# Grid attention: value products from high and low parts, and the softmax division moved from the probabilities to the outputs

**Trace summary.** How to read it: one execution, slowest core, us unless ns; L and a number is a source line. 1 busy time by engine, 2 the same in 40 slices (tenths; PEclk the granted TensorE clock), 3 DMA queues, 4 the chain that set the end, 5 groups by cost and what they waited for, 6 DMA issues and landing times.

```text
span 2167.5 us, 26693 instructions
## 1 busy us (share of the span) xinstructions
PE 2085.9 (96%) x10174; PEld 1693.6 (78%) x10174; DVE 1122.1 (52%) x1861; ACT 722.2 (33%) x977; POOL 863.3 (40%) x456
## 2 busy tenths in 40 slices
PE   6999899999999999998999999999999999999998
PEld 5877787876788888875478888887797777888887
DVE  4344566423788896458738676713665653111112
ACT  5343534323323132344633222123244333222221
POOL 2332433722344444423243444443445333444442
PEclk8999999999999999999999999999999999999999
DMA  4322202422455552231045555422333122223322
GB/s 138 108 73 84 68 1 78 156 78 64 152 193 194 179 177 90 98 112 39 1 136 167 185 192 191 139 82 74 98 119 104 34 69 79 93 91 101 103 84 80
DMA packets 225149, 233.14 MB, mean 108 GB/s; under 512 B 4227, under 2 KB 220116, under 8 KB 224924
## 3 DMA queue, kind: packets, MB, share of 16 engines
q1 hardware_dynamic: 224672, 231.70, 32.9%
q10 hardware_dynamic: 380, 0.11, 0.0%
HBM read 229.55 MB, written 2.24 MB: 107 GB/s over the span
## 4 chain that ended last, share of the span: by engine, by line
PE 87%; DVE 7%; ACT 2%; issue 1%; DMA 1%; POOL 1%; ACTq 0%; DVEq 0%
PE ps L1962 21%; PE ps L1964 21%; PE ps L1963 21%; PE ps L2011 7%; PE ps L2016 4%; PE ps L2567 2%; PE ps L2581 1%; PE ps L2118 1%; PE ps L2304 1%; POOL wL L583 1%; DMA raw<-in_w_xkv_dram 1%; PE ps L2235 1%; ACT wH L710 1%; DVE hnL L1255 1%; DVE T L1268 1%
## 5 line engine op out<-in xcount | busy, mean ns | idle before, releaser
L583 POOL TENSOR_TENSOR wL<-raw,wH 128x1024 fp32r<-128x1024 f32 (+2 forms) x322 | 773.7, 2425 | 1153.1 <-ACT wH L710 1147.2
L710 ACT ACTIVATE wH<-raw 128x2048 fp32r<-128x2048 f32 (+2 forms) x161 | 302.6, 1879 | 492.3 <-PE ps L1964 359.8
L1962 PE MATMUL ps<-hnH,wH 128*128 128x512 f32 x1152 | 455.9, 396 | 5.0 <-POOL wL L583 4.2
L1964 PE MATMUL ps<-hnH,wL 128*128 128x512 f32 x1152 | 449.8, 390 | 0.0
L1963 PE MATMUL ps<-hnL,wH 128*128 128x512 f32 x1152 | 449.0, 390 | 0.0
L1588 DVE SCALAR_TENSOR_TENSOR adacc<-adaw,small,adacc 128x256 f32<-128x256 f32 x336 | 273.7, 815 | 12.0
L1962 PE MATMUL ps<-uH,wH 128*128 128x512 f32 x664 | 262.4, 395 | 2.6 <-DVE uL L1253 1.8
L1964 PE MATMUL ps<-uH,wL 128*128 128x512 f32 x664 | 260.4, 392 | 0.0
L1963 PE MATMUL ps<-uL,wH 128*128 128x512 f32 x664 | 259.9, 391 | 0.0
L1962 PEld LDWEIGHTS ps<-hnH,wH 128*128 128x128 f32 x1152 | 217.0, 188 | 50.3 <-issue 6.7
L1964 PEld LDWEIGHTS ps<-hnH,wL 128*128 128x128 f32 x1152 | 216.6, 188 | 46.0
(11 more groups left out here) (386 smaller groups left out, 2988.7 us busy)
## 6 DMA issues: line engine op xcount, KB each, us to landing
raw<-in_ffn_w_dram SPq DMA_DIRECT2D x60, 1024.0 KB, 5.3
adaw<-in_ada_w_dram SPq DMA_DIRECT2D x48, 1024.0 KB, 7.3
raw<-in_w_dram SPq DMA_DIRECT2D x32, 1024.0 KB, 5.4
raw<-in_w_in_dram SPq DMA_DIRECT2D x14, 1024.0 KB, 5.5
raw<-in_od_w_in_dram SPq DMA_DIRECT2D x12, 1024.0 KB, 5.4
raw<-in_w_xkv_dram SPq DMA_DIRECT2D x8, 1024.0 KB, 5.4
raw<-in_ffn_w_dram SPq DMA_DIRECT2D x8, 768.0 KB, 4.2
raw<-in_ev_w_in_dram SPq DMA_DIRECT2D x5, 1024.0 KB, 5.3
```

Source lines behind the costliest of these rows:

```text
L583: nc.gpsimd.tensor_tensor(wL[n % 2][:, k0:k1, 0:c], raw[n % 2][:, k0:k1, 0:c], wH[n % 2][:, k0:k1, 0:c].bitcast(F32), ALU.subtract).then_i ...
L710: nc.scalar.activation(wH[n % 2][:, 0:kc, 0:c], raw[n % 2][:, 0:kc, 0:c], ACT.Copy).then_inc(w_hi, 1)
L1962: nc.tensor.matmul(out_ap, wh, xh, start=first, stop=False)
L1964: return nc.tensor.matmul(out_ap, wl, xh, start=False, stop=last)
```

**Timings so far.**

| what | value |
|---|---|
| median of 3 runs | 2167.8 us (2167.32 to 2170.47) |
| profiled execution, its own time | 2169.23 us |
| its span in the profile | 2167.5 us |
| granted TensorE clock, mean | 0.982 |
| PE busy | 2085.9 us (96%) |
| DVE busy | 1122.1 us (52%) |
| ACT busy | 722.2 us (33%) |
| POOL busy | 863.3 us (40%) |
| grid attention, first reduction of scores to last value product | about 1005.1 to 1081.2 us |

**Task.**

```python
def grid_attention(q, k, v, cos, sin, q_gain, k_gain):
    q = apply_rope(rms_norm(q) * q_gain, cos, sin)
    k = apply_rope(rms_norm(k) * k_gain, cos, sin)
    ...
    def block(q_blk):
        s = jnp.einsum('bkgqd,bksd->bkgqs', q_blk, kt).astype(jnp.float32) * scale
        p = jax.nn.softmax(s, axis=-1).astype(vt.dtype)
        return jnp.einsum('bkgqs,bksd->bkgqd', p, vt)
    ...

def pool_attention_mixer(h, w_in, w_pool, b_pool, pool_scale, q_gain, k_gain, w_out, cos, sin):
    ...
    a = (jnp.einsum('bsgc,gcd->bsgd', pooled, w_pool) + b_pool).reshape(B, S, POOL_DIM) * pool_scale
    att = grid_attention(...)
    return jnp.concatenate([a, att], axis=-1) @ w_out
```

**Modification.** The transposed probabilities, not divided by their sums now, are kept as a high part (ScalarE's copy out of PSUM) and a low part (a VectorE subtraction out of PSUM). The values are kept as a high and a low part as well, with 64 columns of zeros on either side, so that one product of 128 output rows puts a head into its half of the bank and adds zero to the other. A float32 value product becomes three fp32r products. The row sums of all steps are kept; for each pair of heads VectorE takes their reciprocals, GpSimd spreads them, TensorE transposes the result, ScalarE copies it out of PSUM, and VectorE multiplies the output of the pair with it. In ScalarE's stream the order in a step stays: exponential of step s, then copy of step s-3. In VectorE's stream the subtraction of step s-4 stands ahead of the reduction of step s.

```diff
--- before.py
+++ after.py
@@ -121,6 +121,8 @@
 POOL_STEP = (17, 19, 25, 27)
+SUMS_STEP = (11, 21, 29, 35)
+SUMS_BANK = (3, 0, 0, 3)
 OUT_BANK = {"cross": 0, "grid": 1}
@@ -287,7 +289,7 @@
-    pr = [place(f"pr{i}", [P, S], F32, HN + (26624 if i == 3 else 2048 * i))[0] for i in range(PR_RING)]
+    pr = [place(f"pr{i}", [P, S], F32, HN + (22528 if i == 3 else 2048 * i))[0] for i in range(PR_RING)]
     pT = [place(f"pT{i}", [P, TB, S], F32, HN + 6144 + 8192 * i)[0] for i in range(2)]
@@ -332,7 +334,12 @@
     evq = place("evq", [P, 5, S], F32, AR + 8704)[0]
-    evv = place("evv", [P, TB, P], F32, AR + 18944)[0]
+    gpH = [place(f"gpH{i}", [P, TB, S], F32R, HN + 6144 + 8192 * i)[0] for i in range(2)]
+    gpL = [place(f"gpL{i}", [P, TB, S], F32R, o)[0] for i, o in enumerate((HN + 24576, AR + 8704))]
+    gsc = place("gsc", [P, S], F32, AR + 16896)[0]
+    gvp = place("gvp", [P, 2, TB, 5 * 64], F32R, ROFF[1])[0]
+    gout = R[0]
+    gsx = place("gsx", [P, S], F32, AR + 25088)[0]
     evf = R[0]
@@ -433,6 +440,8 @@
         p_done, p_mm = sem("p_done"), sem("p_mm")
+        g_pad, g_pl, g_inv, g_sx, g_bc, g_sc, g_out, v_hi = (
+            sem("g_pad"), sem("g_pl"), sem("g_inv"), sem("g_sx"), sem("g_bc"), sem("g_sc"), sem("g_out"), sem("v_hi"))
@@ -617,12 +626,29 @@
             pool.wait_ge(e_inv, 1)
-            lows(n + 1, AT["ev_out"][0] + 1)
+            lows(n + 1, n + 3)
+            for half in range(2):
+                nc.gpsimd.memset(gvp[:, half, :, 0:64].bitcast(F32), 0.0)
+                nc.gpsimd.memset(gvp[:, half, :, 128:192].bitcast(F32), 0.0)
+                nc.gpsimd.memset(gvp[:, half, :, 256:320].bitcast(F32), 0.0).then_inc(g_pad, 1)
+            lows(n + 3, AT["ev_out"][0] + 1)
             pool.wait_ge(mx_done, ATT["grid"]["step0"] + 10)
+
+            def inverse_sums(o):
+                pool.wait_ge(g_inv, o + 1)
+                if o:
+                    pool.wait_ge(g_bc, o)
+                nc.gpsimd.tensor_copy(gsx.rearrange("p (i h c) -> p i h c", i=TB, h=2),
+                                      hrs[:, 8 * o:8 * o + 8].rearrange("p (h i x) -> p i h x", h=2, x=1).to_broadcast(
+                                          [P, TB, 2, 64])).then_inc(g_sx, 1)
+
+            inverse_sums(0)
             g = 0
             for grp, w in enumerate(WINDOWS):
+                if grp == 3:
+                    inverse_sums(1)
                 pool.wait_ge(blk_taken, TAKEN[BLOCK0[AT["ev_in"][0]] + 7 + grp])
@@ -639,6 +665,9 @@
                 nc.gpsimd.tensor_tensor(pd[:, grp, :], pd[:, grp, :], pu[:, grp, 8:8 + S], ALU.subtract).then_inc(p_done, 1)
+
+            inverse_sums(2)
+            inverse_sums(3)
@@ -788,6 +817,39 @@
                         nc.scalar.activation(uH[:, c["col0"] + o, :], ps[OUT_BANK[kind] + o % 2][:], ACT.Copy).then_inc(op_hi, 1)
+
+            def grid_attention(beside):
+                step0 = ATT["grid"]["step0"]
+                ns = GA_H * TB
+                for s in range(ns + 10):
+                    g = step0 + s
+                    if s < ns:
+                        act.wait_ge(mx_done, g + 1)
+                        act.wait_ge(tp_done, g - PR_RING + 1)
+                        m = g % PR_RING
+                        nc.scalar.activation(pr[m][:], ps[4 + g % 2][:], ACT.Exp, bias=nmax[:, m:m + 1],
+                                             accum_out=hstat[:, s:s + 1]).then_inc(ex_done, 1)
+                    t = s - 3
+                    if 0 <= t < ns:
+                        h, i = t // TB, t % TB
+                        act.wait_ge(tp_done, step0 + t + 1)
+                        if i == 0 and h >= 2:
+                            act.wait_ge(pv_done, ATT["grid"]["pv0"] + h - 1)
+                        nc.scalar.activation(gpH[h % 2][:, :, i * P:(i + 1) * P],
+                                             ps[6 + (step0 + t) % 2][:].rearrange("p (j t) -> p j t", j=TB),
+                                             ACT.Copy).then_inc(pt_done, 1)
+                    if s - 1 in SUMS_STEP:
+                        o = SUMS_STEP.index(s - 1)
+                        act.wait_ge(g_bc, o + 1)
+                        if o:
+                            act.wait_ge(g_out, o)
+                        nc.scalar.activation(gsc[:], ps[SUMS_BANK[o]][:], ACT.Copy).then_inc(g_sc, 1)
+                    if s in beside:
+                        beside[s]()
+                    if s >= 16 and s % 8 == 0:
+                        o = s // 8 - 2
+                        act.wait_ge(g_out, o + 1)
+                        nc.scalar.activation(uH[:, 4 + o, :], gout[:], ACT.Copy).then_inc(op_hi, 1)
@@ -1058,7 +1120,7 @@
-            attention("grid", {2: lambda: queries_high(2), 6: lambda: queries_high(3),
+            grid_attention({2: lambda: queries_high(2), 5: lambda: queries_high(3),
                                **{s + 1: lambda j=j: pool_high(j) for j, s in enumerate(POOL_STEP)}})
@@ -1325,6 +1387,45 @@
+            def grid_attention(beside):
+                step0 = ATT["grid"]["step0"]
+                ns = GA_H * TB
+                for s in range(ns + 10):
+                    t = s - 4
+                    if 0 <= t < ns:
+                        h, i = t // TB, t % TB
+                        dve.wait_ge(pt_done, step0 + t + 1)
+                        if i == 0 and h >= 2:
+                            dve.wait_ge(pv_done, ATT["grid"]["pv0"] + h - 1)
+                        if t == TB:
+                            dve.wait_ge(g_ql, 4)
+                        ts = slice(i * P, (i + 1) * P)
+                        nc.vector.tensor_tensor(gpL[h % 2][:, :, ts], ps[6 + (step0 + t) % 2][:].rearrange("p (j t) -> p j t", j=TB),
+                                                gpH[h % 2][:, :, ts].bitcast(F32), ALU.subtract).then_inc(g_pl, 1)
+                    if s < ns:
+                        g = step0 + s
+                        m = g % PR_RING
+                        dve.wait_ge(sc_done, g + 1)
+                        chain(nc.vector.tensor_reduce(nmraw[:, m:m + 1], ps[4 + g % 2][:], AX, ALU.max))
+                        nc.vector.tensor_scalar(nmax[:, m:m + 1], nmraw[:, m:m + 1], -1.0, None, ALU.mult).then_inc(mx_done, 1)
+                    if s >= 9 and s % 8 == 1 and s < ns + 8:
+                        o = s // 8 - 1
+                        dve.wait_ge(ex_done, step0 + 8 * o + 8)
+                        if o < 4:
+                            nc.vector.reciprocal(hrs[:, 8 * o:8 * o + 8], hstat[:, 8 * o:8 * o + 8]).then_inc(g_inv, 1)
+                    if s in beside:
+                        beside[s]()
+                    if s >= 15 and s % 8 == 7:
+                        o = s // 8 - 1
+                        dve.wait_ge(pv_done, ATT["grid"]["pv0"] + 2 * o + 2)
+                        dve.wait_ge(g_sc, o + 1)
+                        if o:
+                            dve.wait_ge(op_lo, Q0["ev_mix"] + MIX_OUT[o - 1] + 1)
+                        nc.vector.tensor_tensor(gout[:], ps[1 + o % 2][:], gsc[:], ALU.mult).then_inc(g_out, 1)
+                    if s >= 17 and s % 8 == 1:
+                        o = s // 8 - 2
+                        low_op(Q0["ev_mix"] + MIX_OUT[o], uL[:, 4 + o, :], gout[:], uH[:, 4 + o, :])
+
             def fox_attention(beside):
@@ -1694,7 +1795,13 @@
             dve.wait_ge(v_tr, 1)
-            nc.vector.tensor_copy(evv[:], ps[4][:].rearrange("p (a c) -> p a c", a=TB)).then_inc(v_row, 1)
+            def value_part(half):
+                return gvp[:, half, :, 64:320].rearrange("p a (k c) -> p a k c", c=P)[:, :, :, 0:64]
+
+            values_in = ps[4][:].rearrange("p (a k c) -> p a k c", a=TB, k=2)
+            nc.vector.tensor_copy(value_part(0), values_in).then_inc(v_hi, 1)
+            dve.wait_ge(v_hi, 1)
+            nc.vector.tensor_tensor(value_part(1), values_in, value_part(0).bitcast(F32), ALU.subtract).then_inc(v_row, 1)
             take_pool(0)
@@ -1729,7 +1836,7 @@
-            attention("grid", {0: lambda: take_pool(3), 4: lambda: queries_low(2), 8: lambda: queries_low(3),
+            grid_attention({0: lambda: take_pool(3), 4: lambda: queries_low(2), 7: lambda: queries_low(3),
                                **{s + 1: lambda j=j: pool_scaled(j) for j, s in enumerate(POOL_STEP)},
@@ -2140,6 +2247,73 @@
+
+            def grid_attention():
+                step0, pv0, q0 = ATT["grid"]["step0"], ATT["grid"]["pv0"], Q0["ev_mix"]
+                ns = GA_H * TB
+
+                def scores(s):
+                    g, h, i = step0 + s, s // TB, s % TB
+                    if g >= 2:
+                        pe.wait_ge(ex_done, g - 1)
+                    if i == 0 and h % 4 == 0:
+                        pe.wait_ge(g_kl, h // 4 + 1)
+                    if i == 0 and h % 2 == 0:
+                        pe.wait_ge(g_ql, h // 2 + 1)
+                    q, ts = (gqe, gqd)[h % 2][h // 2], slice(i * P, (i + 1) * P)
```

(58 more changed lines are left out.)

**Outcome.** Change in run time: +0.9%.

| what | before | after |
|---|---|---|
| median | 2167.89 us (4 runs, 2167.32 to 2170.47) | 2188.57 us (4 runs, 2186.99 to 2189.53) |
| ratio | | 1.009, 95% interval 1.0077 to 1.0103 |
| span in the profile | 2167.5 us | 2186.6 us |
| first reduction of the grid attention to first product of the output projection | 1005.09 to 1081.19 us: 76.10 us | 1006.96 to 1101.41 us: 94.45 us |
| fifth to last reduction of scores, 27 steps | 60.62 us, 2.25 us each | 76.16 us, 2.82 us each |

The change costs 20.7 us. In the profiled executions the stage of the grid attention grew by 18.35 us, 15.54 us of it in the 27 steps between the fifth and the last reduction.

The account below looks back on a forecast made before the run. TensorE's stream was taken to bound the grid attention before, a VectorE-ScalarE ring after. Ring +18.5 us, value parts +0.7, first steps about -1, tail about -0.5: +17.7 us, carried whole to 2185.5 us, range 2178 to 2195.

Parts of the forecast that it names:

- a ring between VectorE and ScalarE: Grid attention: exponential, copy, subtraction and reduction in series in every step, 18.5 us more over 27 steps; 93% slower.
- The expected gain on TensorE: Value products of the grid attention: three single-pass products shrink TensorE's step by 0.3 us, about 8 us in all.
- The rival named in the prediction: Grid attention: copy and subtraction overlap the reductions, TensorE stays the bound, its 8 us are gained, 2160 us; 4% faster.
- The size of the ring: Grid attention, 27 steps: links of 0.68, 0.63, 0.69 with 0.72 to the next instruction, and 0.90 us; 2.93 us a step, 79.1 us.
- The first steps: First four steps of the grid attention: without division they give back about 1 us.
- The tail: End of the grid attention, behind its steps: gives back about 0.5 us.
- The value parts: VectorE ahead of the grid attention stage: high and low parts of the values add 0.7 us.
- its upper bound: Range's upper end, 2195 us: GpSimd's beside work may stretch the subtractions, and idle time may lower TensorE's clock.

**Why the prediction was right: a ring between VectorE and ScalarE.**

The forecast was 2185.5 us in a range of 2178 to 2195 us; 2188.57 us was measured, 2167.89 us before. Direction and main cause held; three terms of the sum were off and partly cancelled, so that the total came this close is in part luck.

**The main cause, foreseen and shown.** From the fifth of its 32 steps on the changed attention puts four things in series: the exponential of step s-1 (ScalarE), the copy of the transposed probabilities of step s-4 behind it (ScalarE), the subtraction that makes their low part (VectorE), and the reduction of the scores of step s behind that (VectorE), whose maximum the next exponential needs. By start times the links are 0.68 + 0.62 + 0.61 + 0.90 = 2.81 us, and the steps were 2.82 us long where they had been 2.25 us on average. Over the 27 steps from the fifth to the last reduction that is 15.54 us of the 20.7 us. Other orders and added work show it. With the subtraction put behind the reduction, the same instructions took 2166.97 us, no different from before (ratio 0.9995, 0.9982 to 1.0007). With ScalarE's copy put ahead of its exponential instead, they took 2162.14 us. 18.9 us of additional VectorE work in the time in which VectorE waits for the copy lengthened the 27 steps by 1.17 us; the same work put on the ring lengthened them by 15.99 us. A fourth value product, an estimated 7.4 us of TensorE work, lengthened them by 0.93 us and the kernel not at all (2188.08 us). Nor does TensorE's clock set the step: it was 2.81 to 2.82 us long at a granted clock of 0.50 (1070 to 1072 us) as at 1.00 (1075 to 1085 us).

**The expected gain on TensorE.** The prediction put it at 0.3 us a step, about 8 us, and held it lost in the ring's idle time. That is what happened: TensorE was busy 15.2 to 15.8 of 20 us in the attention, where it had been 19.4 to 20. The gain is there once the ring is gone: with ScalarE's copy ahead of its exponential the step is 1.94 us against 2.25 us before, 0.31 us less, and the kernel 0.41% faster than the kernel before measured beside it (0.28% to 0.53%). The prediction had put TensorE's work at 1.8 us a step, a little low: these steps took 1.94 us with TensorE busy 19.29 of 20 us. The rival named in the prediction, no ring and 2160 us, did not come true for the changed kernel; with the copy moved it took 2162.14 us.

**The size of the ring, too large.** 2.93 us a step was forecast, 2.82 us measured, 15.5 us in sum and not 18.5 us. The subtraction itself took 0.69 us as its twin had, but the reduction behind it started 0.61 us after it, not 0.72 us. The trace of before had both figures for the same pair, a subtraction out of PSUM and a reduction behind it, 0.60 us and 0.71 us:

```profile
1038.41 0.68 DVE L1253 TENSOR_TENSOR uL<-ps,uH 128x512 fp32r<-128x512 f32 x1
1039.01 0.68 DVE L1314 TENSOR_REDUCE small<-ps 128x1 f32<-128x512 f32 x1
...
1056.72 0.68 DVE L1253 TENSOR_TENSOR uL<-ps,uH 128x512 fp32r<-128x512 f32 x1
1057.43 0.69 DVE L1314 TENSOR_REDUCE small<-ps 128x1 f32<-128x512 f32 x1
```

The Trainium skill, "VectorE: DVE Perf Modes", section on the TRN2 errata, gives (N + 151) / 0.96 ns for a float32 addition of two tensors of N elements a partition, an estimate of 691 ns for 512; the 0.69 us that the trace records for this subtraction agrees.

**The first steps, wrong sign.** From the first to the fifth reduction the prediction gave back about 1 us, as the divisions go. They took 7.28 us (1006.96 to 1014.24) and not less than the 6.05 us of before, 1.23 us more. The first three intervals did get shorter, by 0.46 us in sum, but in the fifth step VectorE already waits 1.91 us for the first copy, which the prediction left out, and the fourth interval took 3.39 us instead of 1.70 us.

**The tail, wrong sign.** From the last reduction to the first product of the output projection 9.43 us became 11.01 us, 1.58 us more, where 0.5 us less was forecast. Here TensorE is needed again, and it ran slowly: in 1090 to 1097 us its granted clock was 0.52, close to the lower of its two levels, 1.2 GHz, after 5 us in which it was busy 2.68 us; two value products started 0.42 us apart at 1091.15 us, 0.24 us at 1098.88 us. "TensorE: Matmul & The Clock Gate" of the Trainium skill, Part 1, says that a gate sets TensorE's clock by how busy it has been lately; the rows agree. With the ring cut, by the order on VectorE or on ScalarE, the clock was 1.00 over these steps and the tail took 9.56 us and 8.43 us. But the cost is not fixed: with the ring in place and more VectorE work in each step, in its gap or on the ring, the tail took 9.57 us and 9.45 us at a clock of 0.83 and 0.82, against 11.01 us at 0.72. So the idle time that the ring gives TensorE can be paid once more, behind it, by up to about 1.5 us here; that it is paid in every execution is not shown, as each kernel has one profile. The prediction had this as a reason for its upper bound and not as a term of the sum.

**The value parts.** 0.7 us was forecast for the copy turned into a copy and a subtraction ahead of the stage. The two started 0.71 us apart (980.56 and 981.27 us), on the path.

So what failed are sizes and signs of terms of the sum: the ring 3.0 us too large, the first steps 2.2 us and the tail 2.1 us too small. They add up to 1.3 us too little; that the first error nearly cancels the other two was luck. With the value parts the change cost 0.71 + 18.35 = 19.06 us where it acts. The spans of the two profiled executions differ by as much (19.1 us), but in part by chance: the attention began 1.87 us later, 1.16 us more than the value parts explain, and what follows it took 1.12 us less. The other 1.6 us to the 20.7 us between the medians is no more than single executions of one kernel differ by (2167.32 to 2170.47 us before, 2186.99 to 2189.53 us after). The start of the attention alone differed by up to 7 us between profiled executions of the changed kernel and its variants, whose code ahead of it was the same; where that comes from stays open.

**What stays open.** With the subtraction behind the reduction a step took 2.19 us, with the copy ahead of the exponential 1.94 us. One place of the timeline of the former shows a value product waiting 0.61 us for the subtraction and the next scores queued behind it; that this is the whole difference was only read, not tried. Open too is how often the tail runs at the lowered clock for as long as in the changed kernel's profile.

**What to carry to other kernels.**

Before adding an instruction to an engine's step, write down for each engine the order within a step and which step's data each instruction takes, and look for a closed path that advances by one step only: its links, taken from start to start, are a lower bound of the step however idle the engines are. Here an instruction on data four steps old stood ahead of one on fresh data, and was itself waiting for something queued behind the last fresh result; turning round either pair removed the ring. A stage whose engines are all below full while its steps have equal length calls for the list of waits before it calls for cheaper instructions.

**What the runs showed of the hardware.**

- A VectorE instruction can start before the record of the one ahead of it ends: a reduction started 0.61 us after a subtraction recorded with 0.69 us, and a reduction 0.59 us after another recorded with 0.68 us. A ring has to be added up from start times of the pair itself.
- TensorE's granted clock was 0.52 in the 7 us behind a stretch in which TensorE was busy 2.68 of 5 us, and stayed at 1.00 in the tail behind a stretch in which it was busy 8.00 of 8 us (the kernel with the copy ahead of the exponential).
- What a low clock costs depends on who waits. At 0.50 a step of the ring with three value products kept its 2.82 us; with four products two steps grew to 3.12 and 3.26 us; in the tail, where TensorE is needed again, 11.01 us at a clock of 0.72 stand against 9.57 us at 0.83.
